# Early weight blocks in tiles of their own, one transfer for the small columns, and x by token group normalized in place

## The diff under test

The four `ada` blocks and head 0's block are issued one behind the other at the start, the four into tiles `first0` to `first3` that lie where other tensors are used later. The small per-feature vectors become one tensor `cols`, loaded first; masks, identity and the cached states are loaded last, and groups 1 and 2 of x after head 0's block has arrived. x lies as one tile per token group, contiguous in memory; a new item `xn` multiplies it in place by the reciprocal root, and scale and shift are then divided between VectorE (5 blocks) and ScalarE (3 blocks). The output is stored in the new layout, and the order of the first items goes group by group.

```diff
-    order += [("ada", 0), ("rms", 0, 0), ("ada", 1), ("ada", 2), ("rms", 0, 1), ("ada", 3), ("mod", 0, 0), ("rms", 0, 2),
-              ("mod", 0, 1), ("pf", 0, 0), ("mod", 0, 2), ("pf", 0, 1), ("pf", 0, 2), ("gl", 0)]
-    order += [("pq", 0, tg) for tg in range(3)]
+    order += [("rms", 0, 0), ("xn", 0), ("ada", 0), ("ada", 1), ("ada", 2), ("ada", 3), ("mod", 0, 0), ("pf", 0, 0), ("pq", 0, 0)]
+    order += [("rms", 0, 1), ("xn", 1), ("mod", 0, 1), ("pf", 0, 1), ("pq", 0, 1)]
+    order += [("rms", 0, 2), ("xn", 2), ("mod", 0, 2), ("pf", 0, 2), ("gl", 0), ("pq", 0, 2)]
...
-        xT = alloc("xT", [128, KC, T], F32)
+        xT = [alloc("xT%d" % tg, [128, KC, n], F32) for tg, (_, n, _) in enumerate(TGS)]
...
+        cols = alloc("cols", [128, 132], F32)
+        cT, badaT, g1c, g2c, fgc, lb0, lb1 = [cols[:, a:b] for a, b in (
+            (0, 16), (16, 64), (64, 72), (72, 80), (80, 88), (88, 96), (96, 104))]
...
+        first = [at("first%d" % q, [128, SLOT], BF16, o) for q, o in enumerate((o_zp, o_xb, R0 - 8 * T, o_bb))]
+        slots = (ring[:, 0], ring[:, 1], ring2, ring3) + tuple(fow) + tuple(first)
...
         for b in range(4):
-            add_block(("ada", b), w_ada_d[b], b % 2)
+            add_block(("ada", b), w_ada_d[b], 10 + b)
         add_block(("h", 0), w_head_d[0], 0)
...
+                    if layer == 0:
+                        act.wait_ge(v_G, 2)
+                        act.wait_ge(v_xn, 2 * (tg + 1))
+                        for kc in range(DVE_KC, KC):
+                            act.activation(hT[:, kc, t0:t0 + n], xT[tg][:, kc, :], AF.Identity,
+                                           bias=modT[:, kc, g:g + 1], scale=G1[:, kc, g:g + 1]).then_inc(a_h, 1)
...
-            dve.wait_ge(d_small, N_SMALL)
-            dve.tensor_copy(pwb[:], pw32[:]).then_inc(v_set, 1)
+            dve.wait_ge(d_cols, 16)
...
+                elif kind == "xn":
+                    tg = it[1]
+                    t0, n, g = TGS[tg]
+                    dve.wait_ge(d_x[tg], 32)
+                    dve.wait_ge(a_rs, 2 * (tg + 1))
+                    for hf in range(2):
+                        xh = xT[tg][:, 4 * hf:4 * hf + 4, :]
+                        dve.tensor_tensor(xh, xh, rstd[:, t0:t0 + n].unsqueeze(1).broadcast_to([128, 4, n]),
+                                          ALU.mult).then_inc(v_xn, 1)
+                elif kind == "mod" and it[1] == 0:
+                    _, layer, tg = it
+                    t0, n, g = TGS[tg]
+                    dve.wait_ge(v_G, 2)
+                    dve.wait_ge(v_xn, 2 * (tg + 1))
+                    for kc in range(DVE_KC):
+                        dve.tensor_scalar(hT[:, kc, t0:t0 + n], xT[tg][:, kc, :], G1[:, kc, g:g + 1],
+                                          modT[:, kc, g:g + 1], ALU.mult, ALU.add).then_inc(v_h, 1)
...
-            load_block(0)
-            load_block(1)
+            for b in range(4):
+                load_block(wb_of[("ada", b)])
+            load_block(wb_of[("h", 0)])
+            pool.wait_ge(d_x[1], 32)
+            load_block(wb_of["v"])
+            pool.dma_start(out=pwb[:], in_=poolw_d.rearrange("g c d -> c g d")).then_inc(d_pw, 16)
...
+            sp.dma_start(out=cols[:], in_=cols_d).then_inc(d_cols, 16)
             x_load(0)
-            for tns, src in small:
-                sp.dma_start(out=tns[:], in_=src).then_inc(d_small, 16)
-            sp.dma_start(out=pw32[:], in_=poolw_d.rearrange("g c d -> c g d")).then_inc(d_small, 16)
+            sp.wait_ge(d_w[wslot[wb_of[("h", 0)]]], 16)
             x_load(1)
             x_load(2)
+            for tns, src in late_consts:
+                sp.dma_start(out=tns[:], in_=src).then_inc(d_late, 16)
```

More of the change, by code:

```diff
@@ L213, in din @@
         return nc.dram_tensor(name, list(shape), dt, kind="ExternalInput").ap()
-    x_d = din("x", [128, KC, T])
-    cT_d = din("cT", [128, 16])
+    x_d = din("x", [128, KC * T])
+    cols_d = din("cols", [128, 132])
     s0_d = din("s0", [128, 4, 2, 128])
-    fneg_d = din("fneg", [128, 2, NT])
     poolM_d = din("poolM", [128, POOL_COLS], BF16)
@@ L225, in build_nc @@
     w_ada_d = din("w_ada", [12, 128, KC * 512])
[L226 to L229, removed]
     w_v_d = din("w_v", [128, KC * 512])
@@ L234, in build_nc @@
     w_mrg_d = din("w_mrg", [8, 128, 2 * KC * 128 + 2 * 512])
-    lb0T_d = din("lb0T", [128, 8])
-    lb1T_d = din("lb1T", [128, 8])
-    hngT_d = din("hngT", [128, 4])
     poolw_d = din("poolw", [4, 128, 128])
-    pscT_d = din("pscT", [128, 4])
     wout_d = din("wout", [2, 128, KC * 512])
@@ L242, in build_nc @@
     wffout_d = din("wffout", [8, 128, FC * 128])
-    y_d = nc.dram_tensor("y", [128, KC, T], F32, kind="ExternalOutput").ap()
+    y_d = nc.dram_tensor("y", [128, KC * T], F32, kind="ExternalOutput").ap()
     st_d = nc.dram_tensor("st", [5, 2, 4, 128, 128], F32, kind="ExternalOutput").ap()
@@ L277, in build_nc @@
         kn = alloc("kn", [128, T + HALF], BF16)
-        cT = alloc("cT", [128, 16], F32)
+        cols = alloc("cols", [128, 132], F32)
+        cT, badaT, g1c, g2c, fgc, lb0, lb1 = [cols[:, a:b] for a, b in (
+            (0, 16), (16, 64), (64, 72), (72, 80), (80, 88), (88, 96), (96, 104))]
+        hng, psc = cols[:, 104:108], cols[:, 108:112]
+        fneg = cols[:, 112:132].rearrange("p (d c) -> p d c", d=2)
         scT = alloc("scT", [128, 2, 8], BF16)
-        badaT = alloc("badaT", [128, 48], F32)
         modT = alloc("modT", [128, 48, 2], F32)
-        g1c = alloc("g1c", [128, 8], F32)
-        g2c = alloc("g2c", [128, 8], F32)
-        fgc = alloc("fgc", [128, 8], F32)
         G1 = alloc("G1", [128, 8, 2], F32)
         G2 = alloc("G2", [128, 8, 2], F32)
-        lb0 = alloc("lb0", [128, 8], F32)
-        lb1 = alloc("lb1", [128, 8], F32)
         lbc = alloc("lbc", [128, 8], F32)
         omlb = alloc("omlb", [128, 8], F32)
-        hng = alloc("hng", [128, 4], F32)
-        psc = alloc("psc", [128, 4], F32)
-        fneg = alloc("fneg", [128, 2, NT], F32)
         h0c = alloc("h0c", [128, 2, NT], F32)
@@ L314, in build_nc @@
         ktok = alloc("ktok", [128, 2, T], BF16)
+        o_xb = off[0]
         Xb = alloc("Xb", [128, 2, NT, 128], F32)
-        pw32 = at("pw32", [128, 4, 128], F32, off[0])
         q32 = alloc("q32", [128, T], F32)
+        o_zp = off[0]
         zpool = alloc("zpool", [128, NT, 512], BF16)
@@ L331, in build_nc @@
         assert o_fo[1] + FC * 256 <= R0 and o_fo[5] + FC * 256 <= o_bb
-        slots = (ring[:, 0], ring[:, 1], ring2, ring3) + tuple(fow)
+        first = [at("first%d" % q, [128, SLOT], BF16, o) for q, o in enumerate((o_zp, o_xb, R0 - 8 * T, o_bb))]
+        slots = (ring[:, 0], ring[:, 1], ring2, ring3) + tuple(fow) + tuple(first)
         gateA = at("gateA", [128, 2, T], F32, o_bb - 8 * (T + 8) - 8 * T)
@@ L342, in sem @@
             return stack.enter_context(nc.semaphore(name))
-        d_small, d_x = sem("d_small"), [sem("d_x%d" % i) for i in range(3)]
-        d_w = [sem("d_w%d" % i) for i in range(10)]
+        d_cols, d_late, d_pw = sem("d_cols"), sem("d_late"), sem("d_pw")
+        d_x = [sem("d_x%d" % i) for i in range(3)]
+        d_w = [sem("d_w%d" % i) for i in range(14)]
         d_pm, d_inv = sem("d_pm"), sem("d_inv")
@@ L350, in build_nc @@
         t_full, t_sq = sem("t_full"), sem("t_sq")
+        v_xn, v_h = sem("v_xn"), sem("v_h")
         a_lb, a_lno, a_sc, a_sq, a_rs, a_h, a_v, a_zp = [
@@ L398, in build_nc @@
         wblocks, wb_of, wslot, wturn, wprev = [], {}, [], [], []
-        in_slot = [[] for _ in range(10)]
+        in_slot = [[] for _ in range(14)]
         def add_block(key, src, slot):
@@ L452, in wtile @@
             return slots[wslot[k]][:, o:o + n_el].rearrange("p (a b) -> p a b", a=shp[0])
[L454 to L457, removed]
+        late_consts = [(rmask, rmask_d), (identb, idb_d), (mfm, mf_d), (mbm, mb_d), (s0t, s0_d)]
+        N_LATE = 16 * len(late_consts)
+        ACT_KC = 3
+        DVE_KC = KC - ACT_KC
         def v_s_of(hh, dr, c):
@@ L524, in _ @@
                     wv = wtile(k, 0, (KC, 512))
-                    pe.wait_ge(a_h, 8 * (tg_of(i) + 1))
+                    pe.wait_ge(a_h, ACT_KC * (tg_of(i) + 1))
+                    pe.wait_ge(v_h, DVE_KC * (tg_of(i) + 1))
                     pt = bank_for(it, 0)
@@ L537, in _ @@
                     if hh == 0:
-                        pe.wait_ge(a_h, 8 * (tg + 1))
+                        pe.wait_ge(a_h, ACT_KC * (tg + 1))
+                        pe.wait_ge(v_h, DVE_KC * (tg + 1))
                     feat(bank_for(it, 0), wtile(k, KC * 128, (KC, 128)), tg)
@@ L547, in _ @@
                     ptb = bank_for(it, 0).bitcast(BF16)
-                    pe.wait_ge(v_set, 1)
+                    pe.wait_ge(d_late, N_LATE)
                     pe.wait_ge(v_kd, 2 * hh + dr + 1)
@@ L634, in _ @@
                     pt = bank_for(it, 0)
-                    pe.wait_ge(v_set, 1)
+                    pe.wait_ge(d_pw, 16)
```

(89 more changed lines are left out.)

## The computation

```python
def rmsnorm(x, g):
    y = x * lax.rsqrt(jnp.mean(x * x, axis=-1, keepdims=True) + EPS)
    return y * g

def trunk_layer(x, mod, s0_fwd, s0_bwd, grid, lb, norm1_g, w_in, ...):
    shift1, scale1, gate1, shift2, scale2, gate2 = [m[:, None, :] for m in jnp.split(mod, 6, axis=-1)]
    h = rmsnorm(x, norm1_g) * (1.0 + scale1) + shift1
    zq, zf_fwd, zf_bwd, zi, zog, zpool, zga, zgb = jnp.split(h @ w_in, SPLITS, axis=-1)
    o_a, S_f, S_b = hgrn2_branch(zq, zf_fwd, zf_bwd, zi, zog, lb, ...)   # gated linear recurrence, both ways
    ...                                                                  # pooling branch o_b
    merged = sigmoid(zga) * (o_a @ w_branch_a) + sigmoid(zgb) * (o_b @ w_branch_b)
    x = x + gate1 * (merged @ w_out)
    h2 = rmsnorm(x, norm2_g) * (1.0 + scale2) + shift2
    g_part, u_part = jnp.split(h2 @ w_ffn_in, 2, axis=-1)
    return x + gate2 * ((silu(g_part) * u_part) @ w_ffn_out), S_f, S_b

# mod = silu(c) @ w_ada + b_ada for each kind of tokens; the output gets a final rmsnorm
```

## The kernel as it stood

| what | value |
| --- | --- |
| time, median of the runs | 764.37 us |
| span of the profiled execution, slowest core | 758.5 us (cores 745.7 to 758.5) |
| busy TensorE matmul | 623.4 us, 82% |
| busy VectorE, ScalarE, GpSimd | 279.8, 252.7, 110.5 us |
| TensorE busy in 0 to 20, 20 to 40, 60 to 70, 90 to 100 us | 0.00, 0.99, 0.78, 9.94 us |
| chain that ended last: TensorE, issue, DMA | 69%, 7%, 6% of the span |
| one pass of VectorE over 512 float32 columns in the first normalization (L892) | 660 ns |
| the same on ScalarE, scale and shift into `hT` (L726) | 647 ns |

### Its profile

The page is one execution under the profiler, slowest core; times in us unless marked ns, Lnnn a source line. Parts: engine busy times, 40 slices in busy tenths (PEclk is TensorE's granted clock), DMA queues, the critical chain, the costliest instruction groups (busy, mean ns, idle before and its releaser), DMA issues.

```text
span 758.5 us, 11843 instructions; the slowest of 8 cores (745.7 to 758.5 us)
## 1 busy us (share of the span) xinstructions
PE 623.4 (82%) x3858; PEld 342.1 (45%) x3920; DVE 279.8 (37%) x487; ACT 252.7 (33%) x416; POOL 110.5 (15%) x185
## 2 busy tenths in 40 slices
PE   0043897968687677889999869999999999999995
PEld 0021344544344443545555334555555555444464
DVE  0004472385857622534334453222121221111333
ACT  0155853474738225112222556211111111112111
POOL 0000120665637313000000000000000000000000
PEclk9999999987869688989999988999999999999998
DMA  8895352550516857497537023454555322000203
GB/s 168 208 190 97 89 123 55 86 90 2 91 19 114 137 167 208 112 221 168 98 67 143 1 48 65 94 94 94 102 111 113 69 40 38 2 0 1 112 33 135
DMA packets 25514, 72.13 MB, mean 95 GB/s; under 512 B 3312, under 2 KB 12016, under 8 KB 21488
## 3 DMA queue, kind: packets, MB, share of 16 engines
q0 software_dynamic: 6912, 44.57, 34.3%
q1 hardware_dynamic: 18544, 26.81, 11.8%
HBM read 108.07 MB, written 7.86 MB: 153 GB/s over the span
## 4 chain that ended last, share of the span: by engine, by line
PE 69%; issue 7%; DMA 6%; DVE 6%; ACT 5%; SPq 3%; POOL 2%; DVEq 0%; ACTq 0%; POOLq 0%
PE ps L478 41%; PE ps L675 12%; PE ps L660 4%; PE ps L651 3%; SPq L1133 3%; DMA ring<-w_mrg 3%; PE ps L528 3%; ACT hT L726 2%; POOL Xb L1104 2%; DVE ntmp L892 2%; DMA ring<-w_ada 1%; PE ps L492 1%; DMA pw<-poolw 1%; PE ps L516 1%; DVE kT L925 1%
## 5 line engine op out<-in xcount | busy, mean ns | idle before, releaser
L478 PE MATMUL ps<-hT,ring 128*128 128x512 bf16 (+1 forms) x1784 | 346.8, 353 | 16.7 <-DMA ring<-w_mrg 7.6
L478 PEld LDWEIGHTS ps<-hT,ring 128*128 128x128 bf16 x1824 | 181.2, 100 | 175.6 <-issue 37.4
L1031 DVE TENSOR_TENSOR actT<-ps,silt 128x512 bf16<-128x512 f32 (+1 forms) x66 | 39.7, 602 | 146.8 <-PE ps L478 138.6
L844 ACT ACTIVATE silt<-ps 128x512 f32<-128x512 f32 (+1 forms) x66 | 34.6, 526 | 143.3 <-PE ps L478 142.8
L675 PE MATMUL ps<-actT,fow 128*128 128x512 bf16 (+1 forms) x390 | 71.7, 343 | 0.3
L1024 DVE SCALAR_TENSOR_TENSOR xT<-ps,modT,xT 128x512 f32<-128x512 f32 (+1 forms) x48 | 31.3, 660 | 94.7 <-PE ps L675 72.9
L710 ACT ACTIVATE sqb<-xT 128x512 bf16<-128x512 f32 (+1 forms) x48 | 25.9, 555 | 107.5 <-DVE xT L1024 74.2
L675 PEld LDWEIGHTS ps<-actT,fow 128*128 128x128 bf16 x396 | 38.8, 98 | 32.9
L492 PE MATMUL ps<-scT,ring 128*128 128x2 bf16 x384 | 11.9, 165 | 45.1 <-ACT scT L685 38.5
L660 PE MATMUL ps<-mergedT,ring 128*128 128x512 bf16 (+1 forms) x190 | 38.4, 364 | 0.2
L528 PE MATMUL ps<-ring,hT 128*128 128x512 bf16 x157 | 36.3, 389 | 0.9 <-ACT sqb L804 0.4
(11 more groups left out here) (120 smaller groups left out, 611.3 us busy)
## 6 DMA issues: line engine op xcount, KB each, us to landing
ring<-w_ada POOLq DMA_DIRECT2D x12, 1024.0 KB, 11.5
ring<-wffin POOLq DMA_DIRECT2D x11, 1024.0 KB, 8.3
xT<-x SPq DMA_DIRECT2D x8, 1024.0 KB, 18.7
ring<-w_mrg POOLq DMA_DIRECT2D x8, 768.0 KB, 8.8
fow<-wffout POOLq DMA_DIRECT2D x6, 704.0 KB, 11.1
y<-xT SPq DMA_DIRECT2D x8, 512.0 KB, 3.0
ring<-w_head POOLq DMA_DIRECT2D x4, 768.0 KB, 10.1
invb<-invc SPq DMA_DIRECT2D x4, 640.0 KB, 8.7
```

The costliest lines, as they stand in the source:

```text
L478: ins = pe.matmul(pt[:, 0:n], w[:, kc, :], hT[:, kc, t0:t0 + n], start=kc == 0, stop=kc == KC - 1)
L844: act.activation(silt[:, N[it] % 2, 0:n], ps_of(it, 0)[:, 0:n], AF.Silu, bias=0.0, scale=1.0).then_inc(a_ff, 1)
L1031: dve.tensor_tensor(actT[:, j, t0:t0 + n], ps_of(it, 1)[:, 0:n], silt[:, N[it] % 2, 0:n], ALU.mult).then_inc(v_act, 1)
```

## Measured

Change in run time: +0.46%.

The changed kernel takes 767.38 us (median) where the kernel before takes 763.64 us; the ratio is 1.0046, 95% interval 1.0031 to 1.0061, so about 3.5 us slower. Some executions, before and after the change alike, show a lower granted clock on one die and take 781 to 813 us; the ratios, and the times given under Experiments, are without them.

The account below looks back on a forecast made before the run. It took the value projection's start as deciding, TensorE being nearly always busy afterwards: gate projection near 42 us plus a 52 us serial chain gives about 94, against 93.26 before. It expected 763.5 us, between 754 and 773.

Parts of the forecast that it names:

- The early start is given back by a serial chain: Before the value projection: ScalarE's program order makes each group's squares wait for the previous group's projection evictions, returning nearly all the gain.
- The chain takes 52 us from the first gate projection: From first gate projection to value projection: x of group 1, its sums, passes, scale, matmuls, then group 2; sum 52 us.
- squares to root of group 1: In the chain before the value projection: group 1's squares, sums, Ln and Exp take 10.6 us, as for group 0.
- the two in-place passes: In group 1's part of the chain: two passes over x, 2048 columns each, 4.7 us.
- The first gate projection starts near 42 us: At the kernel's start: with early loads the first gate projection begins near 42 us instead of 72.
- The total of the loads: At the kernel's start: five blocks (5.0 MB) and the first x group (2.1 MB) need 38 us, start about 40.
- A price per MB: For the early loads: casting loads cost about 6.0 us per MB of the engines' time, plain ones 3.7.
- The value projection starts at 94 us, or at 92 if the clock recovers sooner: Value projection's first matmul, at 93.26 us before: about 94 us after the change, or 92 with sooner clock recovery.
- What follows the value projection shifts with it: Behind the value projection's start: TensorE is nearly always busy, so everything later should move by the same amount.
- Strongest other way, head block at 48 us and 780 us in all: Rival at the start: five casts and eight cores' demand delay head block, restarts run at low clock; no separate chance given.

## Looking back

### Why the prediction was wrong

The measured 3.5 us come mainly from a place that the prediction did not look at: the second load of x, for the residual, in the merge stage. The new layout makes each partition's x contiguous, so this load goes in 864 packets instead of 3,083 (core 0). There it lands in 17.4 instead of 26.9 us and takes the transfer engines from the merge weights, which land in 18.7 instead of 13.3 us; on the mean of the cores in 17.7 and 17.2 us in two profiles, instead of 12.8 and 13.2. In the merge stage TensorE then waits for them 4.6 and 4.7 us on that mean instead of 3.1 and 3.5. Behind waits of 4.5 to 7.0 us its next 16 matmuls take 5.2 to 6.4 us, against 3.6 us without a wait; on core 0 the granted clock fell to 0.50 of full speed there. The stage takes 95.6 and 95.8 us instead of 92.7 and 93.5. With that one load put back into rows of 2 KB and 1 KB, and the rest of the change kept, the kernel took 764.38 us, ratio to the kernel before 0.9995 (0.9977 to 1.0013). Against the 1.0046 of the whole change this gives back (1.0046 - 0.9995) x 764 = 3.9 us, about 1.8 us either way. With the load held back until the fifth merge block, the weights landed in 9.0 us, the merge stage took 89.2 us and the kernel 761.19 us.

Point by point:

- *The early start is given back by a serial chain.* This held, and it is why so large a change at the start brings nothing. The first gate projection came forward from 72.4 to 44.7 us on core 0, and the value projection still started at 95.8 instead of 93.3 us; over all cores at 94.3 and 93.4 us in two profiles, instead of 92.1 and 91.9. ScalarE cannot start a group's squares before it has evicted the projections of the group before. For group 2 nothing else held them; for group 1, x came last on core 0, 2.3 us after that copy. With only the sums and scale of group 2 listed ahead of group 1's projections the value projection started at 80.2 us and the kernel took 751.38 us, ratio to the kernel before 0.9894 (0.9837 to 0.9951). The Trainium skill, page "PSUM — Partial Sum Buffer", section "Engine vs sequencer instructions", says that ScalarE's queue is strictly first in, first out. This trace agrees: group 2's squares start at 79.79 us, right behind the copy of group 1's query projection that begins at 79.31 us.
- *The chain takes 52 us from the first gate projection.* Measured on core 0: 95.76 - 44.73 = 51.0 us. Its terms came close: squares to root of group 1 from 54.50 to 65.12 us, 10.6 as forecast; the two in-place passes 4.5 us against 4.7.
- *The first gate projection starts near 42 us.* It was 44.7. The total of the loads was nearly right, since head 0's block was in at 42.9 us against some 40. But the fourth modulation block, which the bias, the scale factor, and the scale and shift of x wait for, was not far ahead of it: its matmuls start at 39.92 us, and 4.8 us of work follow. A price per MB gives the end of a queue and not the place of one block in it. This is 2.7 us of the start.
- *The value projection starts at 94 us, or at 92 if the clock recovers sooner.* On core 0 it started at 95.8: 2.7 us from the first gate projection, less 1.0 from the chain. The clock did not recover sooner: from 40 to 95.8 us the mean granted clock is 0.69 of full speed, where it was 0.97 from 40 to 93.3 us before. The 763.5 us forecast, below the 764.4 of the kernel before, does not follow from 94 us, which is later than 93.3; it lies between the two values.
- *What follows the value projection shifts with it.* This is the step that failed: the prediction put what lies behind the value projection at no change. The stretch up to the merge stage did shift (215.4 and 217.1 us before, 217.7 and 217.1 after); the merge stage itself grew by 2.1 to 3.1 us, since the second load of x now goes ahead of the merge weights. The diff showed the cause: it changes the layout of x for every load of it, and the prediction priced only the first one.
- *Strongest other way, head block at 48 us and 780 us in all.* It did not come about: the block was in at 42.9 us and the kernel took 767.4 us.

The 1.3 to 2.4 us by which the value projection starts later on the mean of the cores do not show in the time of the kernel whose second load alone is back in small rows: its value projection starts at 94.7 us, and it takes as long as the kernel before, within about 1.4 us either way. Whether these microseconds are made up for later or hidden in the differences between cores is left open. That the forecast of 763.5 us lies near the time of that kernel is therefore in part luck.

The Trainium skill, page "DMA: Bandwidth & Descriptors", section "Queues, rings and completion order", says that each transfer engine takes turns among its queues and takes one whole packet from a queue before it goes on to the next. By that rule a queue with larger packets gets more of the engine. The trace agrees if the packets that the profile counts are those: SyncE's mean packet grew from 5.16 MB / 3,083 = 1.7 KB to 5.24 MB / 864 = 6.1 KB, and its loads landed sooner while GpSimd's landed later.

### What to carry to other kernels

When a change brings the first work forward, follow each engine's list from there to the next stage that is always busy: work that stands behind another group's evictions in one engine's program gives the gain back, and moving it ahead in the list can be worth more than the earlier loads. When a layout changes, list every transfer that uses it, and for each ask what else is in flight then; a load that nobody waits for should go in when the loads that somebody waits for are through.

### What was not expected of the hardware

Larger rows made one load faster and the program slower. The same 5.2 MB of x beside the merge weights, with a mean packet of 6.1 instead of 1.7 KB, pushed the other queue's 768 KB from 13.3 to 18.7 us on core 0; back in small rows it was 14.6 us. On the mean of the cores it is 12.8 and 13.2, then 17.7 and 17.2, then 13.1 us. SyncE shows the same from the issuing side: the six large transfers were all issued within 4.1 us in the kernel after, and the six of before took 25.4 us (as 24 transfers in small rows, 29.7 us), so small rows also held the issuing queue back. The timeline of SyncE, before and after:

```profile
311.01 25.41 SPq L1121 DMA_DIRECT2D xT<-x  x6
```

```profile
315.83 4.10 SPq L1142 DMA_DIRECT2D xT<-x  x6
```
